# Constants loaded in two parts around the first weight chunk, and the first chunk's low part computed ahead of the tokens' low part

## The chip, the cores and the metric

The kernel runs on one core of a Trainium2 chip. The metric is the device time of one execution in microseconds (us), lower being better. The core has five engines, each with its own instruction queue: TensorE (PE, matrix products), VectorE (DVE), ScalarE (ACT), GpSimd (POOL) and SyncE (SP, which here only starts transfers from HBM). They meet through semaphores. Transfers started by any of them run on the same 16 DMA engines.

## The reference

Two transformer-like blocks run one after the other on 256 tokens of width 1024, batch 1, all in float32. The first lines of the first block are what the change touches: a norm of the tokens, and then one wide product.

```python
def hybrid_layer(x, pre_norm_w, w_in, ...):
    h = rmsnorm(x, pre_norm_w)                  # x: (1, 256, 1024)
    proj = jnp.einsum('bsd,de->bse', h, w_in)   # w_in: (1024, 10256)
    q_a, k_a, v_a, z_a, q_b, ... = jnp.split(proj, IN_OFFSETS, axis=-1)
    o_a = moba_attention(rope(q_a), rope(k_a), v_a)        # causal attention, 8 heads
    o_b = gated_deltanet(q_b, k_b, v_b, g, beta)           # after a width-4 convolution
    merged = sigmoid(gate_a) * (o_a * silu(z_a)) @ w_branch_a + sigmoid(gate_b) * (...) @ w_branch_b
    return x + rmsnorm(merged @ w_out, post_norm_w)

def second_block(x, ...):
    h = x + mixed_attention(rmsnorm(x)) @ w_o
    h = h + moe(rmsnorm(h))                     # top 4 of 32 experts, each 1024 -> 2*1024 -> 1024
    h = h + sigmoid(rmsnorm(h) @ w_ple_gate) * (p @ w_ple_proj)
    return rmsnorm(h, g_final)
```

## The kernel before

The program is one long function. It walks through the reference in stages. At the end of a stage, `Stage.end` (L108) lets PE, ACT, DVE and POOL each drain, raise the semaphore `stage`, and wait until all four have done so. The stages around the change are the first (norm of the tokens, turning them to feature-major) and the second (the product with the first eight chunks of `w_in`).

**Weights come in chunks** of 1024 rows by 512 columns, 2 MB each. `plan` lists them in the order of use. A chunk lies in one of three slots of `ring`, and SP loads it (`load_chunk`, L1752). Chunks 0, 1 and 2 find free slots and are issued without a wait; each later load waits until PE has done the products of the chunk that had the slot before (semaphore `unit`).

**Each factor is split in a high and a low part**, and a product is three products: high by high, high by low, low by high. For a chunk, ACT copies it into the rounded type, which is the high part (`Moves.split`, L385), and raises `split_high`; DVE then subtracts the high part from the chunk, which leaves the low part (L395), and raises `split_low`. PE waits for `split_low` before the first product of a chunk (`weights_there`). Inside the second stage `Moves.ahead` splits chunk g+2 when PE is at chunk g.

**The tokens** `xs` come by one transfer (L1762), the table of constants `cst` (128 partitions by 3032 numbers, 1516 KB) by a second (L1763). The first 128 columns of `cst` are the identity matrix `ident`, with which PE turns tiles; the columns `small` hold the epsilon of the norms among others. `norm_act` (L438, L443) sums the squares of each token and takes the root with that epsilon; `norm_dve` (L451, L457) takes the reciprocal and scales the tokens into `oat`; `turn_pe` (L467) turns them by 16 transposes into four banks of PSUM; `turn_high` (L497) on ACT and `turn_low` (L507) on DVE write the high and the low part of the turned tokens (`ht_r` and `va_r`). Each of the two is eight instructions of 128x256.

**The order around the change** is written out by hand in the block of each engine. ACT waits for `x_in` and for `const_in`, then does the norm, the high part of chunk 0, the high part of the tokens, the high part of chunk 1, and ends the stage. DVE scales, writes the low part of the tokens, then the low part of chunk 0, and ends the stage. PE waits for `const_in` and for the scaled tokens, turns them, and ends the stage. POOL issues its small loads (norm weights, router weights and others), waits for `const_in` and ends the stage. SP does not take part in stages; its first loads are the tokens, the constants, and chunks 0, 1 and 2, in this order.

The rest of the kernel, in this order: the attention of the first block, the gated delta rule, the branch products, the second block's attention, and the experts. The expert part loops over a list of experts; every item streams 12 MB of weights (four loads of `w_gu`, two of `w_dn`) through six slots.

Of the kernel before, what the change touches and what calls it, by code (L numbers as in the profile page):

```python
# [7 lines left out]
P = 128  # L8
# [8 lines left out]
CAP = 64  # L17
# [6 lines left out]
EPS = 1e-6  # L24
# [20 lines left out]
def constants():  # L45

    r, c = np.arange(P)[:, None], np.arange(P)[None, :]
    same = (r // CHUNK) == (c // CHUNK)
    causal = np.where(c <= r, 0.0, NEG)
    parts = {  # L50
        "ident": r == c,
        "ones": np.ones((P, P)),
        "causal": np.concatenate([causal, np.zeros((P, P)), causal], 1),
        "strict": np.concatenate([r < c, np.ones((P, P)), r < c], 1),
        "upto": same & (r <= c),
        "chunk": same,
        "later": r > c,
        "earlier": r < c,
    }
    h, c2 = r % CHUNK, c[:, :CHUNK]  # L60
    parts["tri"] = h <= c2
    parts["eye"] = h == c2
    for s in LEVELS:
        parts[f"level{s}"] = (c2 // s % 2 == 1) & (h // s == c2 // s - 1)
    parts["column"] = np.broadcast_to(c[:, :64] == 31, (P, 64))
    for hh in range(2):
        q = c[:, :8]
        parts[f"rows{hh}"] = r % 32 == q // 4 * HEADS + 4 * hh + q % 4
    rot = np.zeros((P, 32))
    for base in (0, 64):  # L70
        for i in range(16):
            rot[base + 16 + i, i] = -1.0
            rot[base + i, 16 + i] = 1.0
    parts["rot"] = rot
    half = np.arange(P) % 16
    inv1 = np.power(np.float32(500000.0), -half.astype(np.float32) * np.float32(2.0 / 32)).astype(np.float32)
    ang = np.arange(T, dtype=np.float32)[None, :] * inv1[:, None]
    parts["cos"], parts["sin"] = np.cos(ang), np.sin(ang)
    parts["freq"] = np.power(np.float32(10000.0), -(2 * half).astype(np.float32) / np.float32(32))[:, None]
    parts["slots"] = np.broadcast_to(np.arange(CAP * (MAXROUND + 1)), (P, CAP * (MAXROUND + 1)))  # L80
    parts["row"] = np.arange(P)[:, None]
    parts["small"] = np.broadcast_to([EPS, P * EPS, 1.0, CAP, 2.0 * CAP, 3.0 * CAP], (P, 6))
    parts["bsel"] = (r % NEXP == c[:, :NEXP]) & (r < 3 * NEXP)
    at, cols = 0, {}
    for name, a in parts.items():
        cols[name] = (at, at + a.shape[1])
        at += a.shape[1]
    return np.concatenate([np.asarray(a, np.float32) for a in parts.values()], 1), cols
# [25 lines left out]

def hybrid_two_block_kernel(nc, I, out):
    const_np, CC = constants()
    with ExitStack() as ctx:
        def sb(name, shape, dt=F32):
            return ctx.enter_context(nc.sbuf_tensor(name, shape, dt))
# [12 lines left out]
        S = Sems()  # L132
# [10 lines left out]
        cst = sb("cst", [P, const_np.shape[1]])  # L143
# [117 lines left out]
        before_experts = len(plan)  # L261
# [227 lines left out]
        def turn_high(act, dst_r, w_col, b0=0, before=0, heads=False):  # L489

            turned["act"] += before
            for b in range(KD // 2):
                turned["act"] += 1
                act.wait_ge(S["turned"], turned["act"])
                for k in (2 * b, 2 * b + 1):
                    scale = 1.0 if w_col is None else w_col[:, 0:1] if heads else w_col[:, k:k + 1]
                    last = nc.scalar.activation(dst_r[:, k, :], ps[:, b0 + b, (k % 2) * T:(k % 2) * T + T], ACT.Copy, scale=scale)  # L497
                last.then_inc(S["high"], 1)
# [1252 lines left out]
        def _(sp):  # L1751
# [8 lines left out]
                sp.dma_start(c.dst, c.src).then_inc(S[f"chunk_in{c.slot}"], 16)  # L1760

            sp.dma_start(xs[:, :, :], I["x"][0].rearrange("(t p) d -> p t d", p=P)).then_inc(S["x_in"], 16)  # L1762
            sp.dma_start(cst[:, :], I["const"]).then_inc(S["const_in"], 16)  # L1763
            for g in range(before_experts):
                load_chunk(g)

            sp.wait_ge(S["stage"], 4 * 6)
# [80 lines left out]
        def _(pe):  # L1848
            stage = Stage(pe, S["stage"])
            prod = Products(pe)  # L1850
            pe.wait_ge(S["const_in"], 16)
            pe.wait_ge(S["normed"], 1)
            turn_pe(pe, oat_tm, KD)
            stage.end()
# [105 lines left out]
        def _(act):  # L1960
            act_steps[0] = Steps(act, S["act_step"])
            stage = Stage(act, S["stage"])
            moves = Moves(act, 0)
            act.wait_ge(S["x_in"], 16)
            act.wait_ge(S["const_in"], 16)
            norm_act(act, xs, [(0, D)], extra[:, 0, :])
            moves.split(0)
            act.wait_ge(S["w_pre_in"], 16)
            turn_high(act, ht_r, w_pre)
            moves.split(1)  # L1970
            stage.end()
            moves.take(24, lambda i, b: copy_out(act, fm[:, i, :], ps[:, b, 0:T]))
            moves.take(4, lambda i, b: copy_out(act, zb[:, i % 2, BANK * (i // 2):BANK * (i // 2) + BANK], ps[:, b, :]))
            stage.end()
# [85 lines left out]
        def _(dve):  # L2060
            dve_steps[0] = Steps(dve, S["dve_step"])
            stage = Stage(dve, S["stage"])
            moves = Moves(dve, 1)
            norm_dve(dve, xs, [(0, D)], oat_tm)
            dve.wait_ge(S["w_pre_in"], 16)
            turn_low(dve, ht_r, ht_low_r, w_pre)
            moves.split(0)
            stage.end()
            moves.split(1)
            moves.take(24, lambda i, b: copy_out(dve, fm[:, i, :], ps[:, b, 0:T]))  # L2070
# [144 lines left out]
```

## Time and profile before

| | |
|---|---|
| three runs | 1702.73, 1705.94, 1706.21 us; median 1705.94 |
| the profiled execution, its own time | 1697.42 us |
| its span, from first to last instruction | 1695.6 us |
| PE busy | 1525.8 us, 90% |
| mean rate of the DMA engines | 294 GB/s, and about 428 GB/s in the expert part |
| PE's first instruction (transposes) | 18.37 us |
| PE's first product with weights | 30.97 us |

The profiled execution is one execution, and it is 8.5 us shorter than the median of the three timed runs. Numbers of the trace are times inside its span. The profile's page gives each engine's busy time, a picture of the span in 40 slices of 42.4 us each, and the chain of work that ended last. Views by time (timeline, windows) show when an instruction began, how long it took, and in brackets the idle time of its engine just before it and what ended that.

### The profile page before, as it was taken

Reading aid. Unit: us, or ns where it says so; the run is one execution under the profiler, and the core shown is the slowest. Engines: PE = TensorE matmul, PEld = TensorE weight load, DVE = VectorE, ACT = ScalarE, POOL = GpSimd, SP = SyncE. Lnnn points to the kernel's source line nnn. Section 1 sums busy time; section 2 is a strip of 40 time slices with the busy share of each in tenths; the row PEclk is TensorE's granted clock in tenths of the full one; section 3 lists DMA queues with packets and bytes.
Section 4 is the critical chain, followed back from the end, with each engine's and each line's share of the span. In section 5 each row is a group of like instructions: output and inputs, shape, how many; then the busy total and the mean of one; then the engine's idle time right before and its main releaser. Section 6 shows DMA issues by size and latency. Waiting matters only on the chain.

```text
span 1695.6 us, 24438 instructions
## 1 busy us (share of the span) xinstructions
PE 1525.8 (90%) x10051; PEld 893.8 (53%) x10051; DVE 549.5 (32%) x935; ACT 425.3 (25%) x636; POOL 98.4 (6%) x104
## 2 busy tenths in 40 slices
PE   3997897989889878899999999999999999999996
PEld 3985896878676854434443434343333434343335
DVE  4347477456546555312111111111111211111115
ACT  4334355454333431211110111111110111111115
POOL 2004101510000020100000000000000000000000
PEclk9997999999899969899999999999999999999998
DMA  6551351045444125499999999999999999999990
GB/s 218 168 185 45 119 180 51 3 141 178 169 151 150 54 107 232 187 425 428 429 429 427 429 428 429 427 430 428 428 429 428 427 429 430 428 427 431 428 402 25
DMA packets 67828, 498.49 MB, mean 294 GB/s; under 512 B 4512, under 2 KB 6576, under 8 KB 41568
## 3 DMA queue, kind: packets, MB, share of 16 engines
q1 hardware_dynamic: 66336, 494.14, 71.3%
q0 software_dynamic: 1440, 3.60, 0.7%
q8 instruction: 40, 0.66, 0.2%
q14 instruction: 12, 0.10, 0.0%
HBM read 496.67 MB, written 1.05 MB: 294 GB/s over the span
## 4 chain that ended last, share of the span: by engine, by line
DMA 41%; PE 19%; DVE 2%; issue 0%; ACT 0%; SPq 0%; DVEq 0%
DMA ring<-in_w_gu_dram 41%; PE ps L1448 11%; PE ps L1468 2%; PE ps L314 2%; PE ps L1706 1%; PE ps L1476 1%; PE ps L1435 1%; PE ps L1421 0%; PE ps L1462 0%; DVE ring_r L395 0%; PE ps L1518 0%; DVE fm_r L507 0%; DVE ht L483 0%; PE ps L1441 0%; DVE xs L1730 0%
## 5 line engine op out<-in xcount | busy, mean ns | idle before, releaser
L1448 PE MATMUL ps<-ring,zb 128*64 128x512 f32 x2080 | 463.7, 595 | 43.4 <-DMA ring<-in_w_gu_dram 43.4
L1448 PEld LDWEIGHTS ps<-ring,zb 128*64 128x64 f32 x2080 | 144.8, 137 | 343.2 <-issue 247.6
L1468 PE MATMUL ps<-ring,extra 128*64 128x512 f32 x1056 | 233.9, 595 | 0.0
L1681 DVE TENSOR_SCALAR extra<-ps 128x512 f32<-128x512 f32 x33 | 22.8, 692 | 594.2 <-PE ps L1448 594.2
L395 DVE TENSOR_TENSOR ring_r<-ring,ring_r 128x4096 fp32r<-128x4096 f32 (+1 forms) x28 | 122.7, 4387 | 108.4 <-ACT ring_r L385 108.1
L314 PE MATMUL ps<-ht_r,ring_r 128*128 128x256 f32 x768 | 141.1, 286 | 9.3 <-POOLq L111 9.0
L1468 PEld LDWEIGHTS ps<-ring,extra 128*64 128x64 f32 x1056 | 73.1, 137 | 137.3 <-issue 137.3
L1576 ACT ACTIVATE extra<-extra 128x512 f32<-128x512 f32 x33 | 20.8, 631 | 476.2 <-DVE extra L1681 476.2
L385 ACT ACTIVATE ring_r<-ring 128x4096 fp32r<-128x4096 f32 (+1 forms) x32 | 115.1, 3597 | 97.8 <-DMA ring<-in_w_in_dram 59.6
L314 PEld LDWEIGHTS ps<-ht_r,ring_r 128*128 128x128 f32 x768 | 121.9, 195 | 9.8 <-DVEq L111 9.8
L1435 PEld LDWEIGHTS ps<-pick_s,fm 128*128 128x128 bf16 x1632 | 101.2, 166 | 27.5 <-issue 27.5
L314 PE MATMUL ps<-ring_r,ht_r 128*128 128x512 f32 (+1 forms) x320 | 103.0, 399 | 12.8 <-DVE zb_r L2171 5.4
L314 PE MATMUL ps<-va_r,ring_r 128*128 128x256 f32 x384 | 109.8, 286 | 0.0
L1435 PE MATMUL ps<-pick_s,fm 128*128 128x64 bf16 x1632 | 104.9, 226 | 0.6 <-DVE pick_s L1618 0.6
L314 PEld LDWEIGHTS ps<-ring_r,ht_r 128*128 128x128 f32 x320 | 62.4, 195 | 26.2 <-DVE zb_r L2171 5.8
L314 PEld LDWEIGHTS ps<-va_r,ring_r 128*128 128x128 f32 x384 | 75.0, 195 | 0.0
L1582 ACT ACTIVATE extra<-ps 128x512 f32<-128x512 f32 x33 | 19.7, 598 | 219.2 <-PE ps L1468 219.2
L1674 DVE TENSOR_SCALAR extra<-pick_s,route 128x128 f32<-128x128 bf16 x66 | 15.9, 283 | 160.4 <-issue 160.4
L1476 PE MATMUL ps<-extra 64*128 64x512 f32 x264 | 65.6, 615 | 0.8 <-ACT extra L1582 0.8
L326 PE MATMUL ps<-ht_r,ring_r 128*128 128x256 f32 x256 | 53.0, 299 | 0.0
L1576 ACT ACT_TABLE_LOAD x33 | 42.3, 1283 | 9.8 <-DVE wcount L1659 9.2
L390 POOL TENSOR_TENSOR ring_r<-ring,ring_r 128x512 fp32r<-128x512 f32 x32 | 41.7, 1342 | 38.3 <-ACT ring_r L385 38.3
(451 smaller groups left out, 1676.8 us busy)
## 6 DMA issues: line engine op xcount, KB each, us to landing
ring<-in_w_gu_dram SPq DMA_DIRECT2D x130, 2048.0 KB, 24.7
ring<-in_w_dn_dram SPq DMA_DIRECT2D x66, 2048.0 KB, 20.7
ring<-in_w_in_dram SPq DMA_DIRECT2D x23, 2048.0 KB, 9.6
ring<-in_w_branch_a_dram SPq DMA_DIRECT2D x2, 2048.0 KB, 8.3
ring<-in_w_branch_b_dram SPq DMA_DIRECT2D x2, 2048.0 KB, 7.8
ring<-in_w_out_dram SPq DMA_DIRECT2D x2, 2048.0 KB, 9.1
ring<-in_w_o_dram SPq DMA_DIRECT2D x2, 2048.0 KB, 8.5
ring<-in_w_ple_gate_dram SPq DMA_DIRECT2D x2, 2048.0 KB, 24.7
```

The costliest lines, as they stand in the source:

```text
L314: self.last = self.pe.matmul(ps[r0:r0 + rows, bank_of(u), 0:width], lhs(w, x, j), rhs(w, x, j), start=(j == 0 and i == 0), stop=(j == c.k ...
L326: last = self.pe.matmul(ps[:, b, T * (f % 2):T * (f % 2) + T], w[:, j, P * f:P * f + P], x[:, j, :], start=(j == 0 and m == 0), stop=(j == ...
L385: nc.scalar.activation(high_r, c.flat, ACT.Copy).then_inc(S["split_high"], 1)
L390: last = nc.gpsimd.tensor_tensor(low_r[:, a:a + BANK], c.flat[:, a:a + BANK], high_r[:, a:a + BANK].bitcast(F32), ALU.subtract)
L395: self.eng.tensor_tensor(low_r, c.flat, high_r.bitcast(F32), ALU.subtract).then_inc(S["split_low"], 1)
L1435: last = pe.matmul(ps[:, 7, CAP * k:CAP * k + CAP], ub[:, i // NT, i % NT, k:k + KD * (P - 1) + 1:KD], pick_s[:, i % NT, :], start=(i == 0 ...
L1448: last = pe.matmul(ps[64 * (n % 2):64 * (n % 2) + CAP, 4 + n // 2, :], xst[:, k, :], rows[k % 2][:, BANK * n:BANK * n + BANK], start=False ...
L1468: last = pe.matmul(ps[64 * n:64 * n + CAP, 6, :], act_t[:, j, 64 * c:64 * c + CAP], ring[:, 4 + c, D * j + BANK * n:D * j + BANK * n + BAN ...
L1476: last = pe.matmul(ps[:, 2 * t + n, :], pgt[r, P * t:P * t + P], y_sb[r, :], start=False, stop=False, skip_group_check=True)
L1576: nc.scalar.activation(sig, glu, ACT.Sigmoid, scale=1.702).then_inc(S["sig"], 1)
L1582: nc.scalar.activation(y_sb, ps[:, 6, :], ACT.Copy).then_inc(S["y_sb"], 1)
L1681: nc.vector.tensor_scalar(glu, ps[:, 4, :], 7.0, None, ALU.min).then_inc(S["glu"], 1)
```

## The change

The columns `small` move from near the end of the table of constants to right behind `ident`. SP loads the tokens, then only the first 134 columns of the constants (`ident` and `small`, both counted on `x_in`), then chunk 0, then the other 2898 columns (counted on `const_in`), then chunks 1 and 2. ACT and PE wait for `x_in` at 32, not for `const_in`; POOL still waits for `const_in` before it ends the first stage. DVE writes the low part of chunk 0 ahead of the low part of the tokens. ACT ends the first stage ahead of the high part of chunk 1, not behind it.

```diff
@@ constants
         "ident": r == c,
+        "small": np.broadcast_to([EPS, P * EPS, 1.0, CAP, 2.0 * CAP, 3.0 * CAP], (P, 6)),
...
-    parts["small"] = np.broadcast_to([EPS, P * EPS, 1.0, CAP, 2.0 * CAP, 3.0 * CAP], (P, 6))
@@ SP
             sp.dma_start(xs[:, :, :], I["x"][0].rearrange("(t p) d -> p t d", p=P)).then_inc(S["x_in"], 16)
-            sp.dma_start(cst[:, :], I["const"]).then_inc(S["const_in"], 16)
-            for g in range(before_experts):
+            first = CC["small"][1]
+            sp.dma_start(cst[:, 0:first], I["const"][:, 0:first]).then_inc(S["x_in"], 16)
+            load_chunk(0)
+            sp.dma_start(cst[:, first:], I["const"][:, first:]).then_inc(S["const_in"], 16)
+            for g in range(1, before_experts):
                 load_chunk(g)
@@ PE
-            pe.wait_ge(S["const_in"], 16)
+            pe.wait_ge(S["x_in"], 32)
             pe.wait_ge(S["normed"], 1)
@@ ACT
-            act.wait_ge(S["x_in"], 16)
-            act.wait_ge(S["const_in"], 16)
+            act.wait_ge(S["x_in"], 32)
             norm_act(act, xs, [(0, D)], extra[:, 0, :])
             moves.split(0)
             act.wait_ge(S["w_pre_in"], 16)
             turn_high(act, ht_r, w_pre)
+            stage.end()
             moves.split(1)
-            stage.end()
@@ DVE
             norm_dve(dve, xs, [(0, D)], oat_tm)
+            moves.split(0)
             dve.wait_ge(S["w_pre_in"], 16)
             turn_low(dve, ht_r, ht_low_r, w_pre)
-            moves.split(0)
             stage.end()
```

On ACT's queue, at the start of the program, the semaphores on which each instruction waits stand in brackets; lines with - are of the kernel before, lines with + of the changed one. The table load is one that the first function of the norm needs.

```order
-L438 ACT_TABLE_LOAD [waits const_in]
+L438 ACT_TABLE_LOAD
 L438 ACTIVATE extra,ssq<-xs 128x1024 [waits x_in]
 L438 ACTIVATE extra,ssq<-xs 128x1024 [waits act_step]
...
 L497 ACTIVATE ht_r<-ps,cols 128x256
-L385 ACTIVATE ring_r<-ring 128x4096 [waits chunk_in0]
-L385 ACTIVATE ring_r<-ring 128x4096 [waits chunk_in1,stage]
+L385 ACTIVATE ring_r<-ring 128x4096 [waits chunk_in0,stage]
+L385 ACTIVATE ring_r<-ring 128x4096 [waits chunk_in1]
```

The table load waited for the constants and now waits for nothing, and the wait for the stage moved from the high part of chunk 2 to that of chunk 1 (`chunk_in0` is the semaphore of slot 0, which holds chunk 1; chunk 0 lies in slot 2).

On DVE's queue, at the start of the program, after the scaling of the tokens (`oat<-xs`), `va_r` is the low part of the tokens and `ring_r` a part of a chunk.

```order
 L451 RECIPROCAL ssq<-rsd 128x2 [waits rms_root]
 L457 TENSOR_SCALAR oat<-xs,ssq 128x1024 [waits dve_step]
 L457 TENSOR_SCALAR oat<-xs,ssq 128x1024
+L395 TENSOR_TENSOR ring_r<-ring,ring_r 128x4096 [waits split_high]
 L507 SCALAR_TENSOR_TENSOR va_r<-ps,cols,ht_r 128x256 [waits high,w_pre_in]
...
 L507 SCALAR_TENSOR_TENSOR va_r<-ps,cols,ht_r 128x256
-L395 TENSOR_TENSOR ring_r<-ring,ring_r 128x4096 [waits split_high]
 L395 TENSOR_TENSOR ring_r<-ring,ring_r 128x4096 [waits split_high,stage]
```

The low part of chunk 0 moved ahead of the eight instructions that write the tokens' low part.

On SP's queue, at the start, its loads.

```order
 L1762 DMA xs<-in_x_dram 128x2x1024
-L1763 DMA cst<-in_const_dram 128x3032
-L1760 DMA ring<-in_w_in_dram 128x8x512 x3
+L1764 DMA cst<-in_const_dram 128x134
+L1760 DMA ring<-in_w_in_dram 128x8x512
+L1766 DMA cst<-in_const_dram 128x2898
+L1760 DMA ring<-in_w_in_dram 128x8x512 x2
```

One load became two, and chunk 0 moved ahead of the larger of them.

## Rows read from the trace of the kernel before

**Rows 1.** The page: the span in 40 slices, tenths of busy time, and rates.

```profile
PE   3997897989889878899999999999999999999996
...
GB/s 218 168 185 45 119 180 51 3 141 178 169 151 150 54 107 232 187 425 428 429 429 427 429 428 429 427 430 428 428 429 428 427 429 430 428 427 431 428 402 25
```

**Rows 2.** Timeline of PE, 0 to 31 us: start, duration, instruction, count, idle before.

```profile
18.37 3.65 PE L467 MATMUL ps<-cst,oat 128*128 128x128 f32 x16 [18.37 <-DVE oat L457]
30.97 0.55 PE L314 MATMUL ps<-ht_r,ring_r 128*128 128x256 f32 x1 [8.95 <-POOLq L111]
```

**Rows 3.** Timeline of DVE, 0 to 40 us.

```profile
16.61 0.17 DVE L451 RECIPROCAL ssq<-rsd 128x2 f32<-128x2 f32 x1 [16.49 <-ACT rsd L443]
16.81 1.41 DVE L457 TENSOR_SCALAR oat<-xs,ssq 128x1024 f32<-128x1024 f32 x2
23.26 3.23 DVE L507 SCALAR_TENSOR_TENSOR va_r<-ps,cols,ht_r 128x256 fp32r<-128x256 f32 x8 [5.04 <-ACT ht_r L497]
26.41 4.42 DVE L395 TENSOR_TENSOR ring_r<-ring,ring_r 128x4096 fp32r<-128x4096 f32 x1
31.03 8.76 DVE L395 TENSOR_TENSOR ring_r<-ring,ring_r 128x4096 fp32r<-128x4096 f32 x2 [0.21 <-POOLq L111]
```

**Rows 4.** Timeline of ACT, 0 to 35 us.

```profile
11.34 1.28 ACT L438 ACT_TABLE_LOAD   x1 [11.34 <-DMA cst<-in_const_dram]
12.64 1.06 ACT L438 ACTIVATE extra<-xs 128x1024 f32<-128x1024 f32 x1
...
16.28 0.30 ACT L443 ACTIVATE rsd<-ssq,cst 128x2 f32<-128x2 f32 x1
18.81 3.62 ACT L385 ACTIVATE ring_r<-ring 128x4096 fp32r<-128x4096 f32 x1 [2.23 <-DMA ring<-in_w_in_dram]
22.34 3.01 ACT L497 ACTIVATE ht_r<-ps,cols 128x256 fp32r<-128x256 f32 x8
25.19 3.66 ACT L385 ACTIVATE ring_r<-ring 128x4096 fp32r<-128x4096 f32 x1
30.90 3.62 ACT L385 ACTIVATE ring_r<-ring 128x4096 fp32r<-128x4096 f32 x1 [2.05 <-DVEq L111]
```

**Rows 5.** DMA issues: tile, queue, count, KB each, us to landing.

```profile
cst<-in_const_dram SPq DMA_DIRECT2D x1, 1516.0 KB, 10.0
...
xs<-in_x_dram SPq DMA_DIRECT2D x1, 1024.0 KB, 5.1
...
hsc<-in_dt_bias_dram POOLq DMA_DIRECT2D x2, 1.0 KB, 7.2
```

**Rows 6.** Timeline of SP: the first two issues, and that of chunk 3.

```profile
0.72 0.46 SPq L1762 DMA_DIRECT2D xs<-in_x_dram  x1
1.24 0.46 SPq L1763 DMA_DIRECT2D cst<-in_const_dram  x1
...
45.20 0.54 SPq L1760 DMA_DIRECT2D ring<-in_w_in_dram  x1
```

**Rows 7.** Windows: us, five engines' busy us (instructions), PEclk, DMA share, GB/s.

```profile
0.00:6.00 6.00, 0.00 (x0) 0.00 (x0) 0.02 (x1) 0.00 (x0) 4.97 (x13) 1.00 0.67 240
0.00:11.00 11.00, 0.00 (x0) 0.00 (x0) 0.02 (x1) 0.00 (x0) 9.97 (x23) 1.00 0.78 268
...
0.00:13.00 13.00, 0.00 (x0) 0.00 (x0) 0.02 (x1) 1.64 (x2) 10.45 (x23) 1.00 0.83 276
0.00:14.00 14.00, 0.00 (x0) 0.00 (x0) 0.02 (x1) 2.61 (x4) 10.45 (x23) 1.00 0.85 281
0.00:15.00 15.00, 0.00 (x0) 0.00 (x0) 0.02 (x1) 3.60 (x6) 10.45 (x23) 1.00 0.86 286
0.00:19.00 19.00, 0.63 (x3) 0.66 (x4) 1.60 (x4) 5.35 (x8) 10.45 (x23) 1.00 0.90 303
```

**Rows 8.** Windows of the second stage, and the end of the first loads.

```profile
28.00:30.00 2.00, 0.00 (x0) 0.00 (x0) 2.00 (x1) 0.85 (x1) 0.00 (x0) 1.00 0.05 17
...
31.00:36.40 5.40, 5.40 (x25) 5.40 (x26) 5.37 (x2) 3.52 (x1) 0.00 (x0) 1.00 0.00 0
36.40:45.00 8.60, 8.60 (x73) 8.60 (x72) 3.73 (x2) 0.77 (x2) 0.00 (x0) 1.00 0.01 2
45.00:57.00 12.00, 12.00 (x102) 12.00 (x101) 0.42 (x1) 3.03 (x1) 0.00 (x0) 1.00 0.50 176
```

**Rows 9.** PE's waits, 31 to 1640 us: us in total, times, longest.

```profile
PE ps L1448 <- DMA ring<-in_w_gu_dram: 43.4, 53, 1.3
PE ps L1161 <- POOL ring L1076: 13.5, 5, 10.6
```

**Rows 10.** The chain of waits in the expert part: start, us, what.

```profile
869.77 3.68 PE ps L1448 x16
873.60 25.47 DMA ring<-in_w_gu_dram
899.11 3.68 PE ps L1448 x16
```

## The prediction

> **What bounds the kernel now.** I read the page first, for where the kernel is short of work. Its picture of the span [rows 1] has PE at nine tenths or so nearly everywhere, but only three tenths in the first slice, and from the eighteenth slice on the DMA engines move about 428 GB/s without a break: the expert part is a stream of weights. The change touches nothing of that stream. It touches the first slice, so the next view is the timeline of each engine over the first 31 us.
>
> PE [rows 2] does nothing until 18.37, turns the tokens for 3.65 us, and stands again until 30.97, when the first product with weights begins. From there I walk back. What is last before 30.97 is the low part of chunk 0 on DVE, 26.41 to 30.83 [rows 3]; the drain and the semaphore of the stage add 0.14. In front of it DVE wrote the low part of the tokens from 23.26 on. This waited for ACT's high part of the tokens, which began at 22.34, and that stood behind the high part of chunk 0, 18.81 to 22.43 [rows 4]. ACT had waited 2.23 us for chunk 0 to land. So the last wait is the landing of chunk 0 at 18.81, and 12.16 us of work lie between it and the first product. Had the chunk come sooner, the norm would have been next: ACT starts it at 11.34, when the constants land [rows 4], though the tokens had landed at 0.72 + 5.1 = 5.8 [rows 5, 6].
>
> **The change, part by part.** The three parts are the transfers, the waits at the start, and the order on DVE and ACT.
>
> *When the norm starts.* It now needs the tokens and 134 columns of constants, 67 KB. The tokens land at 5.8. The 67 KB (0.07 MB) follow in the same queue; in the first 11 us the engines moved 268 GB/s, so 0.3 us: 6.1. Bounds: not before 5.8; and at most what a tiny load of this stretch took from issue to landing, 7.2 us [rows 5], from an issue at 1.24: 8.4. I take 6.1, since the constants follow the tokens with no gap now. From ACT's start to the root's end it took 16.28 + 0.30 - 11.34 = 5.24 us, of which the first 1.28 are a table load. By the order that load waited for the constants, and in the changed kernel waits for nothing, so it runs in the idle time ahead. The norm on ACT ends at 6.1 + 3.96 = 10.1. DVE's scaling ends and PE begins to turn 18.37 - 16.58 = 1.79 later, at 11.9, and has turned at 15.5 [rows 2 to 4].
>
> *When chunk 0 lands.* Before, 4.70 MB (tokens 1.05, constants 1.55, chunk 2.10) stood in the queue up to its end; now 3.22 MB. The table of windows [rows 7] gives what had been moved in all by a time: 303 x 19 us = 5.76 MB at 19.0, so some 5.7 at the landing at 18.81, which is 1.0 MB over what stood ahead. These are POOL's small loads and the part of later transfers that was already moved. At the landing of the constants (11.24 by rows 5 and 6) it is 268 x 11 = 2.95 MB, 3.0 at the landing, over 2.60: 0.4 more. So chunk 0 should land when 3.22 + 0.4 to 3.22 + 1.0 MB have been moved, 3.6 to 4.2 MB: 276 x 13 = 3.59, 281 x 14 = 3.93, 286 x 15 = 4.29, that is 13.0 to 14.8. A lower end comes from the rate: from 15 to 19 us, when POOL's small loads were over, 5.76 - 4.29 = 1.47 MB went by in 4 us, 368 GB/s. At that rate the 2.17 MB behind the tokens need 5.9 us: 11.7. I take 13.6: inside the reckoning by bytes, a little under its middle because chunk rows seem to go no slower than the constants did. Bounds 11.7 and 14.8.
>
> *From there to the first product.* ACT is free at 10.1 and waits for the chunk: 3.62 to the high part, 17.2. DVE, free since about 11.8, starts the low part of the chunk at once, 4.42 less some 0.1 of overlap with what follows: 21.6. ACT meanwhile writes the high part of the tokens, 17.1 to 20.1; PE had turned them at 15.5, so nothing waits there. DVE then writes their low part: 26.41 - 23.26 = 3.15 us, for eight at 0.4 each, here no longer paced by ACT: 24.8. With 0.14 to PE the first product begins at 24.9. From the landing that is 11.3 us where it was 12.16: the new order on DVE is worth 0.8 by itself, because DVE no longer stands idle while ACT begins the tokens' high part. So 30.97 - 24.9 = **6.0 us earlier**: 5.2 from the landing and 0.8 from the order. With the bounds of the landing it is 4.8 to 7.9.
>
> *Is anything else late at 24.9?* POOL ends the stage only when the rest of the constants is there. By then the same bytes have gone by as when chunk 0 landed before, so by 18.8: 6 us of cover. If that cover were gone, each us would be paid in full.
>
> *ACT's stage end ahead of chunk 1.* The high part of chunk 1 now starts at 24.9 where it started at 25.19; all first loads had landed by 28, as the rate falls to 17 GB/s in the window 28 to 30 [rows 8]. ACT writes the high parts of chunks 1 and 2 from 24.9 to 32.2, DVE their low parts from 28.5 to 37.4. PE needs chunk 1 after four units: before, it began at 30.97 and took until about 45.0, 14.1 us [rows 8], so now at 39.0. It is ready at about 33, 6 us early. Chunk 2 is needed 11.5 us later and has 13 us. The first copies out of PSUM come at 37.4 on DVE, 12.5 us after PE's start where it was 8.8; PE has eight banks and comes to the ninth unit only after 25 us. This edit costs nothing, and by itself brings nothing, as ACT was done at 28.85 and the stage at 30.9.
>
> *One transfer more on SP.* 0.52 us of issue [rows 6], ahead of chunk 0 no more than before, since the first part takes the place of the whole.
>
> *The clock of PE.* The windows [rows 8] show 25 matmuls in 5.40 us after the start, 216 ns each, and then 73 in 8.60, 118 ns each: TensorE at the lower of its two levels (1.2 GHz) and then at the upper (2.4 GHz), although the column of the granted clock reads 1.00 in both. It had stood for 8.95 us; now it stands from 15.5 to 24.9, 9.4 us. I expect the same slow start, give or take 1 us.
>
> *Does the gain reach the end?* Everything behind is released by work, not by time: each chunk from 3 on is loaded when PE has finished a chunk, and PE waits for no transfer between 31 us and the expert part; the largest wait on DMA is 43.4 us in 53 waits inside that part, the next on any engine 13.5 on POOL [rows 9]. The expert items take 29.34 us each (869.77 to 899.11) [rows 10], set by the stream, and the stream starts when the code before it lets it. So the 6.0 us are kept: span 1689.6, own time of the profiled execution 1697.42 - 6.0 = 1691.4. The three runs have a median of 1705.94, 8.5 above that execution; the shift is the same for both, so on the scale of the runs **1699.9**.
>
> **A rule of the skill against the rows.** Tokens and constants, 2.60 MB, took until 11.24 from a first issue at 0.72: 10.5 us [rows 5, 6]. The Trainium skill, page "DMA: Bandwidth & Descriptors", the section that splits a transfer's time into a fixed and a variable part, gives about 2.0 us and then bytes at 436 GB/s. That would make it 8.0 us, an estimate by that page, and the trace does not agree; by it chunk 0 would now land at 0.72 + 2.0 + 7.4 = 10.1. By it the whole gain would be 9.6 us, since the landing at 10.1 meets an ACT that is just free.
>
> **The rivals.**
>
> *The first loads run faster than I reckon.* Suppose chunk 0, with no constants in between, goes at the stream's 428 GB/s [rows 1]. Then the 2.17 MB behind the tokens take 5.1 us and land at 10.9, when ACT is just free. The first product begins 11.3 us later, at 22.2: 8.8 us gained, 1697.1. The Trainium skill's page above points further this way. For it speaks that the constants' stretch, 6 to 11 us, moved 1.51 MB in 5 us, 301 GB/s, the slowest of all. Against it, that POOL's small loads run in just that stretch whatever SP loads.
>
> *The first stage is held by POOL.* If the rest of the constants is overtaken by chunks 1 and 2, it lands with the last of them at about 28, POOL ends the stage then, and PE starts at 28.2: a gain of 2.8, 1703.2. For it: at the landing of chunk 0 before, up to 1.0 MB of other bytes had been moved already, so transfers do overlap. Against: 1.0 MB is far from the 4.2 of two chunks.
>
> *The gain is given back.* A chunk that is not ready would stop PE in the second stage. It would need chunk 1 to come 6 us later than I have it for the whole gain to go: 1705.9. The slack above speaks against it.
>
> *Slower.* The stream of the expert part runs at another rate. The part has about 28 items at 29.34 us that wait for it; 0.22 us more for each takes the whole 6 us, and 0.45 more makes the kernel 6 to 7 us slower: 1712. Deciding point: 29.56 us for an item. For it: the three runs and the profiled one lie between 1697 and 1706, and no other part is long enough to give that. Against: neighbouring items agree to some hundredths, and nothing about these loads is changed.
>
> *The change does not do what it says* is only possible for the part of the table load; if it stayed behind the wait, the norm would end at 11.3, still ahead of the chunk at 13.6, and nothing would change.
>
> **How the numbers follow.** Chances: the forecast 0.64 (with its bounds 4.8 to 7.9: 1698.0 to 1701.1, and 1696.5 to 1703 with the spread of the runs), the faster loads 0.09, POOL 0.10, given back 0.10, slower 0.07. Of this kernel a measurement can tell about 0.2%, 3.4 us, from no change. Faster by more than that: the first two and a little of the others' spread, 0.75. Within it: POOL and the given back, less what spreads out of them, 0.18. Slower: 0.07. For the range I leave out half of the faster loads and the slower case with part of the given back: 1696 to 1705.
>
> **What would show it right or wrong.** In the changed profile the table load should stand in ACT's first 2 us and the first square at 6.1 (5.8 to 8.4). The high part of chunk 0 should start at 13.6 (11.7 to 14.8) after a wait for the DMA, DVE's low part 3.6 us behind it, PE's first product at 24.9 released by DVE's stage end and not by POOL's, and 25 or so slow matmuls behind it. Chunk 3's load should be issued at 39, not 45.2 [rows 6]. Every later landmark, such as the first wait for `w_gu`, should come 6 us earlier. If PE starts at 24.9 but the landmarks are not earlier, the step on what follows is wrong; if PE starts late, the step on the transfers or on POOL; if the items' period is not 29.3, the difference is not of this change.

## The result, and the profile after

The changed kernel takes 1686.57 us, the median of 8 runs (1684.82 to 1696.76); the kernel before, run beside it, 1702.43 us, the median of 8 (1696.71 to 1706.21). The ratio is 0.9916, with a 95% interval from 0.9895 to 0.9937. That is 15.9 us less by the medians where 6.0 were forecast, and the time lies below the range of the prediction. Its profiled execution took 1686.58 us, 10.8 less than that of before, with a span of 1684.7 us.

Two places of the trace hold nearly all of these 10.8 us. The first is the one that the prediction spoke of. Timelines of the changed kernel over the first 30 us (start, duration, instruction, count, idle before and what ended it) follow, ACT first, then DVE and PE.

```profile
0.72 1.28 ACT L438 ACT_TABLE_LOAD   x1 [0.72 <-PEq L2206]
5.94 1.06 ACT L438 ACTIVATE extra<-xs 128x1024 f32<-128x1024 f32 x1 [3.94 <-DMA cst<-in_const_dram]
...
9.58 0.29 ACT L443 ACTIVATE rsd<-ssq,cst 128x2 f32<-128x2 f32 x1
14.29 3.62 ACT L385 ACTIVATE ring_r<-ring 128x4096 fp32r<-128x4096 f32 x1 [4.41 <-DMA ring<-in_w_in_dram]
17.81 3.01 ACT L497 ACTIVATE ht_r<-ps,cols 128x256 fp32r<-128x256 f32 x8
...
17.94 4.43 DVE L395 TENSOR_TENSOR ring_r<-ring,ring_r 128x4096 fp32r<-128x4096 f32 x1 [6.41 <-ACT ring_r L385]
22.28 3.22 DVE L507 SCALAR_TENSOR_TENSOR va_r<-ps,cols,ht_r 128x256 fp32r<-128x256 f32 x8
...
11.68 3.29 PE L467 MATMUL ps<-cst,oat 128*128 128x128 f32 x16 [11.68 <-DVE oat L457]
25.59 0.58 PE L314 MATMUL ps<-ht_r,ring_r 128*128 128x256 f32 x1 [10.62 <-DVEq L111]
```

They answer to [rows 2 to 4]. The table load runs at 0.72 and no longer behind the constants. Chunk 0 is there at 14.29 and no longer at 18.81, DVE does the chunk's low part first, and PE's first product comes at 25.59 and not at 30.97: 5.4 us earlier.

The second place was not in the prediction at all. SP issues the load of `w_ple_proj` when the sixth stage ends and the first loads of experts when the seventh ends, so the two issues bracket the seventh stage, the stick-breaking attention of the second block. The first fence has them in the kernel before, the second in the changed one.

```profile
584.32 0.33 SPq L1768 DMA_DIRECT2D fm<-in_w_ple_proj_dram  x1
625.06 0.81 SPq L1771 DMA_DIRECT2D ring<-in_w_gu_dram  x2
```

```profile
579.45 0.33 SPq L1771 DMA_DIRECT2D fm<-in_w_ple_proj_dram  x1
614.27 0.81 SPq L1774 DMA_DIRECT2D ring<-in_w_gu_dram  x2
```

The stage takes 40.74 us before and 34.82 after. At its start the changed kernel is 4.9 us ahead, at its end 10.8. The clock tells most of it. These are windows of five us (columns as in [rows 7]), of before and then of after:

```profile
605.00:610.00 5.00, 3.20 (x18) 2.66 (x18) 4.83 (x9) 1.57 (x3) 3.52 (x4) 1.00 0.00 0
610.00:615.00 5.00, 3.06 (x18) 2.66 (x16) 3.92 (x10) 1.51 (x3) 0.90 (x1) 0.84 0.00 0
615.00:620.00 5.00, 5.00 (x25) 5.00 (x25) 1.44 (x4) 0.00 (x0) 0.00 (x0) 0.50 0.00 0
```

```profile
600.00:605.00 5.00, 3.24 (x19) 2.52 (x18) 4.79 (x10) 1.38 (x4) 3.70 (x3) 1.00 0.00 0
605.00:610.00 5.00, 3.79 (x30) 3.58 (x31) 4.10 (x10) 1.35 (x3) 0.00 (x0) 1.00 0.00 0
610.00:614.00 4.00, 2.89 (x26) 2.75 (x25) 1.55 (x4) 0.00 (x0) 0.00 (x0) 1.00 0.00 0
```

In both kernels the clock has been at the upper level (2.4 GHz) since the fourth head's products, from about 603 before and 598 after. Before, TensorE is granted half of it (1.2 GHz) again from about 613 on; after, it stays at the upper level until about 615, when the stage is over. Then, at about 613 before and 607 after, come 48 products (L1170 to L1172). The first of their rows and the last, of before and then of after:

```profile
613.31 0.56 PE L1170 MATMUL ps<-va,ring 128*128 128x64 f32 x2 [1.21 <-DVE ring L1317]
...
623.05 0.63 PE L1172 MATMUL ps<-va,ring 128*128 128x64 f32 x2
```

```profile
607.35 0.41 PE L1170 MATMUL ps<-va,ring 128*128 128x64 f32 x2 [1.21 <-DVE ring L1317]
...
612.50 0.39 PE L1172 MATMUL ps<-va,ring 128*128 128x64 f32 x2
```

From the first to the last row that is 9.74 us and 5.15 us: 4.6 us for the same products. What went ahead of them also differs. On the way there PE waits for POOL, which multiplies each head's table with the constant `strict`. First of before, then of after, one POOL row of the eight and one PE row:

```profile
605.79 1.37 POOL L1076 TENSOR_TENSOR ring<-ring,cst 128x384 f32<-128x384 f32 x1 [0.49 <-DVE ring L1308]
...
607.22 0.70 PE L1161 MATMUL ps<-ring,cst 128*128 128x256 f32 x2 [0.72 <-POOL ring L1076]
```

```profile
600.25 1.23 POOL L1076 TENSOR_TENSOR ring<-ring,cst 128x384 f32<-128x384 f32 x1 [0.49 <-DVE ring L1308]
...
601.54 0.70 PE L1161 MATMUL ps<-ring,cst 128*128 128x256 f32 x2 [0.58 <-POOL ring L1076]
```

POOL's product takes 1.37 us before and 1.23 after, though the instruction, its shapes and its types are the same. A head takes 1.87 us and 1.73 us, and PE stands 0.72 or 0.58 us of it. The same holds for two of POOL's three other products with a constant: L762 took 753 ns on average and takes 664, the rotation (L1832) 1482 and takes 1304. The fourth, L748, has the constant as its first operand and the factors of `bd`, each repeated, as its second; it stayed at 1904 and 1909. POOL's split of the chunks, which reads no constant, stayed at 1342 and 1339.

So the first theory, A, was this: putting the six columns `small` behind `ident` moved every constant between there and its old place by 24 bytes, this made POOL's products with a constant shorter, and the closer spacing of PE's work kept the clock up. The rivals: B, that the earlier start of everything shifts how the clock's falls meet the work; C, that it is the chance of single runs.

### The profile page after: what moved, and what is told of

The parts are those of the page before. It is cut to its first block, busy times and chain, and to the rows that moved or that the text cites. A ratio compares the mean times of both kernels' runs of the same rounds, so it can differ in the third digit from the quotient of the medians.

```text
span 1684.7 us, 24438 instructions
## 1 busy us (share of the span) xinstructions
PE 1522.3 (90%) x10051; PEld 890.1 (53%) x10051; DVE 547.3 (32%) x935; ACT 425.2 (25%) x636; POOL 94.7 (6%) x104
## 4 chain that ended last, share of the span: by engine, by line
DMA 41%; PE 20%; DVE 1%; issue 0%; ACT 0%; SPq 0%; DVEq 0%
DMA ring<-in_w_gu_dram 41%; PE ps L1448 11%; PE ps L1468 3%; PE ps L314 2%; PE ps L1706 1%; PE ps L1435 1%; PE ps L1476 1%; PE ps L1421 0%; PE ps L1462 0%; DVE ring_r L395 0%; PE ps L1518 0%; DVE ht L483 0%; DVE fm_r L507 0%; PE ps L1441 0%; DVE xs L1730 0%
## 5 line engine op out<-in xcount | busy, mean ns | idle before, releaser
L1468 PE MATMUL ps<-ring,extra 128*64 128x512 f32 x1056 | 235.6, 599 | 0.0
L1468 PEld LDWEIGHTS ps<-ring,extra 128*64 128x64 f32 x1056 | 73.4, 137 | 138.6 <-issue 138.6
L314 PEld LDWEIGHTS ps<-ht_r,ring_r 128*128 128x128 f32 x768 | 122.1, 195 | 11.3 <-DVEq L111 11.3
L1674 DVE TENSOR_SCALAR extra<-pick_s,route 128x128 f32<-128x128 bf16 x66 | 15.9, 283 | 160.2 <-issue 160.2
```

The costliest lines, as they stand in the source:

```text
L314: self.last = self.pe.matmul(ps[r0:r0 + rows, bank_of(u), 0:width], lhs(w, x, j), rhs(w, x, j), start=(j == 0 and i == 0), stop=(j == c.k ...
L1468: last = pe.matmul(ps[64 * n:64 * n + CAP, 6, :], act_t[:, j, 64 * c:64 * c + CAP], ring[:, 4 + c, D * j + BANK * n:D * j + BANK * n + BAN ...
```

## The experiments

### The move of the table alone, the loads alone, the order on DVE alone, and one constant alone

The first kernel takes the kernel before and moves only the columns.

```diff
         "ident": r == c,
+        "small": np.broadcast_to([EPS, P * EPS, 1.0, CAP, 2.0 * CAP, 3.0 * CAP], (P, 6)),
...
-    parts["small"] = np.broadcast_to([EPS, P * EPS, 1.0, CAP, 2.0 * CAP, 3.0 * CAP], (P, 6))
```

> The kernel before with only the table of constants re-ordered: the six columns small stand behind ident, so every column between them and the old place of small lies 24 bytes further on. Loads, waits and order as before. Theory A (places): POOL's products with a constant take 1.23 us instead of 1.37 in the stick-breaking stage (L1076), 0.66 instead of 0.75 at L762, 1.30 instead of 1.48 in the rotation, TensorE's clock does not fall near 612 us, and the time falls by the part of the gain that the first stage does not give, 5 to 10 us: 1692 to 1697. Theory B (when the work starts decides the clock): nothing changes, 1702. Theory C (chance of the runs): 1702 too, with POOL's times as before.

The second is the changed kernel with 122 more columns behind `small`, so that the constants stand 512 bytes further than before and not 24.

```diff
         "small": np.broadcast_to([EPS, P * EPS, 1.0, CAP, 2.0 * CAP, 3.0 * CAP], (P, 6)),
+        "gap": np.zeros((P, 122)),
...
+    parts["gap6"] = np.zeros((P, 6))
```

> The changed kernel, but with the constants behind small moved by 128 columns (512 bytes) and not by 6, so that they lie as before modulo 512 bytes. Loads, waits and order as in the changed kernel. Theory A (places): POOL's times are those of before (1.37 us at L1076), the clock falls near 607 us, and only the 5.4 us of the first stage are gained: about 1697. Theory B (the earlier start decides the clock): as fast as the changed kernel, 1687.

The third is the kernel before with the order on DVE.

```diff
             norm_dve(dve, xs, [(0, D)], oat_tm)
+            moves.split(0)
             dve.wait_ge(S["w_pre_in"], 16)
             turn_low(dve, ht_r, ht_low_r, w_pre)
-            moves.split(0)
```

> The kernel before with one edit: DVE writes the low part of chunk 0 ahead of the low part of the tokens. Both theories: PE's first product 0.8 us earlier, at 30.2, the total 0.8 us shorter or not to be told from before, 1701.6. If the time of the start decides the clock (theory B), it may move by several us in either direction.

The fourth is the kernel before with the strict mask alone moved by 24 bytes, and all behind it, the tensors behind the table too, by 64.

```diff
         "causal": np.concatenate([causal, np.zeros((P, P)), causal], 1),
+        "gap6": np.zeros((P, 6)),
         "strict": np.concatenate([r < c, np.ones((P, P)), r < c], 1),
+        "gap10": np.zeros((P, 10)),
         "upto": same & (r <= c),
```

> The kernel before with the table changed so that the strict mask alone lies 24 bytes off its place modulo 64 bytes (six zero columns ahead of it, ten behind it). Theory A: only L1076 becomes faster, 1.23 instead of 1.37 us, L762 and the rotation stay, and the clock no longer falls near 612 us: 5 to 6 us gained, 1697. If L1076 is faster and the clock falls all the same, the pace of POOL is not what holds the clock. Theory B: nothing changes, 1702.

Measured, beside 35 runs of the kernel before with a median of 1704.74:

| kernel | median, runs | ratio, 95% interval | mean of L1076, ns | seventh stage, us |
|---|---|---|---|---|
| table alone | 1692.65, 12 | 0.9936 [0.9909, 0.9962] | 1236 | 34.83 |
| loads and order, old places | 1697.44, 12 | 0.9967 [0.9942, 0.9992] | 1371 | 40.84 |
| order on DVE alone | 1700.64, 12 | 0.9990 [0.9967, 1.0014] | 1369 | 40.77 |
| strict mask alone | 1692.46, 12 | 0.9943 [0.9921, 0.9965] | 1235 | 34.83 |

The seventh stage is the time between the two issues of SP shown above. It has two values and nothing between: 40.7 to 40.8 us with the old place of the mask, 34.8 with the new one, whether work starts 5 us earlier or not. That is against B, by which the table alone should change nothing and the loads with the old places should have the whole gain. It is against C too. The strict mask alone, with no edit to any instruction, load or wait, gives as much as the whole table. In that run L762 takes 755 ns as before, and the median is that of the whole table all the same (1692.46 and 1692.65), so no gain from the other constants shows in the time.

The order on DVE alone did what was reckoned: in its profile the chunk is there at 18.30 and PE's first product comes at 29.60, so 11.3 us behind it and not 12.16. The total can't be told from before.

```profile
18.30 3.62 ACT L385 ACTIVATE ring_r<-ring 128x4096 fp32r<-128x4096 f32 x1 [1.58 <-DMA ring<-in_w_in_dram]
...
29.60 0.58 PE L314 MATMUL ps<-ht_r,ring_r 128*128 128x256 f32 x1 [7.43 <-DVEq L111]
```

### Moves of other sizes

The kernel before with zero columns in four places: the strict mask 32 bytes off its place modulo 64, the level masks 8 bytes, the cosines 16.

```diff
+        "gap8": np.zeros((P, 8)),
         "strict": np.concatenate([r < c, np.ones((P, P)), r < c], 1),
+        "gap8b": np.zeros((P, 8)),
...
+    parts["gap2"] = np.zeros((P, 2))
     for s in LEVELS:
...
+    parts["gap14"] = np.zeros((P, 14))
     parts["column"] = np.broadcast_to(c[:, :64] == 31, (P, 64))
...
+    parts["gap4"] = np.zeros((P, 4))
     parts["cos"], parts["sin"] = np.cos(ang), np.sin(ang)
+    parts["gap12"] = np.zeros((P, 12))
```

> The kernel before with zero columns put in the table, so that the strict mask lies 32 bytes off its place modulo 64, the level masks 8 bytes off, and the rotation's cosines 16 bytes off. It asks of what size a move must be for POOL's product to be the shorter one. If only the place modulo 64 bytes counts, all three are shorter (L1076 1.23, L762 0.66, rotation 1.30 us) and the time is that of the strict-mask run, 1692; if 32 bytes is the grain, L1076 stays at 1.37 and the time at 1700 or over, while the other two are shorter; if a move has to be by 24 bytes, none is.

Median 1702.2 of 8 runs, ratio 1.0008 [0.9988, 1.0029]: no change. By groups of POOL's instructions (busy us, mean ns, then idle time before them):

```profile
L768 POOL TENSOR_TENSOR ring<-ring,cst 128x256 f32<-128x256 f32 x24 | 15.3, 665 | 12.4 <-DVE ring L980 6.9 <-PE ps L829 5.0 <-DVE ring L984 0.5
L1082 POOL TENSOR_TENSOR ring<-ring,cst 128x384 f32<-128x384 f32 x8 | 11.0, 1370 | 12.1 <-DVE ring L1314 12.1
L1838 POOL TENSOR_TENSOR extra<-fm,cst 32x512 f32<-32x512 f32 x4 | 5.8, 1484 | 114.0 <-DVEq L117 114.0
```

The lines are L762, L1076 and L1832 of the kernel before, moved by the edit. A move by 8 bytes makes the product shorter, as that by 24 did; moves by 16, 32 and 512 bytes do not. The moves by 8, 16 and 32 bytes were each tried on one of three products only, with the other operand where it was. Why the place matters was not found. The seventh stage takes 40.64 us here, as with the mask at its old place. The run also splits the gain by place: L762 is shorter here by 12% and the total is not.

### Is it the pace of POOL, or the clock?

The kernel before with all constants at their old places. PE does the first product of each of the last four heads twice; the second overwrites the first.

```diff
                 pe.wait_ge(S["masked_sp"], h + 1)
+                if h >= 4:
+                    pe.matmul(b[:, 0:T], con("later"), sp[:, 0:T], start=True, stop=True, skip_group_check=True)
                 pe.matmul(b[:, 0:T], con("later"), sp[:, 0:T], start=True, stop=False, skip_group_check=True)
```

> The kernel before, all constants at their old places, with one product more for each of the last four heads in the stick-breaking stage, ahead of the three real ones (the first of them done twice; the second time overwrites it). POOL's masking stays at 1.37 us a head and sets the pace. If the fall of TensorE's clock at 612 us comes from PE standing idle for 0.72 us in each 1.87 us, the extra product of about 0.4 us keeps it up: the 48 products of L1170 to L1172 take 0.11 us each and not 0.21, and the stage is shorter by 4 to 5 us although PE has more to do: 1697 or below. If the clock falls for another reason, nothing changes or it is 0.2 us longer, 1702.

Median 1695.99 of 10 runs beside 1701.86 of before (23 runs); ratio 0.9963 [0.9946, 0.9980]. PE has more work, and the kernel is faster. POOL's product still takes 1369 ns and a head 1.87 us, but PE now stands 0.29 us of it, and the clock stays up. Rows of PE, and the window that answers to the one of before in which the clock had fallen:

```profile
614.21 0.70 PE L1161 MATMUL ps<-ring,cst 128*128 128x256 f32 x2 [0.29 <-POOL ring L1076]
...
618.86 0.41 PE L1171 MATMUL ps<-va,ring 128*128 128x64 f32 x2 [1.21 <-DVE ring L1318]
...
620.00:625.00 5.00, 4.40 (x40) 4.26 (x39) 2.55 (x6) 0.00 (x0) 0.00 (x0) 1.00 0.00 0
```

The seventh stage takes 36.33 us: 4.4 less than before with POOL no faster, so by the clock, and 1.5 more than with the shorter product. POOL's pace by itself can be reckoned, as an estimate, at eight heads less one by 0.14 us, 1.0 us; most of the rest is the extra product of the last head, 0.4 us that stand on the path.

The Trainium skill, page "TensorE: Matmul & The Clock Gate", in its part on the "warmup" mystery, says that the default state is the throttled one and that activity of the engine is what releases it. This run agrees: four products more, of about 0.5 us each at most, and the stage is 4.4 us shorter.

### The mask put back in the changed kernel, and the tokens first

The changed kernel with the strict mask alone at a multiple of 64 bytes again.

```diff
+        "gap10": np.zeros((P, 10)),
         "strict": np.concatenate([r < c, np.ones((P, P)), r < c], 1),
+        "gap6": np.zeros((P, 6)),
```

> The changed kernel with the strict mask alone back at a place that is a multiple of 64 bytes, all other constants where the change has them or 64 bytes on. If the mask's place is what the prediction missed, L1076 takes 1.37 us again, the stage from the load of w_ple_proj to the first load of experts takes 40.8 us and not 34.8, and the time is that of the changed loads alone, 1695 to 1697, though L762 and the rotation keep their shorter times. If the other constants hold a part of it, it lies between that and 1687.

Beside it the changed kernel itself.

> The changed kernel once more, on the same chip as the next one and e8: 1687, with a second profile.

And a version meant to beat both. In the changed kernel the tokens are turned at 15.0 us and the chunk lands at 14.3, so both are there at once, but ACT stands from 9.9 to 14.3. Here ACT and DVE write the tokens' part first and beside PE's transposes. It ran twice, the second time beside the changed kernel.

```diff
             norm_act(act, xs, [(0, D)], extra[:, 0, :])
-            moves.split(0)
             act.wait_ge(S["w_pre_in"], 16)
             turn_high(act, ht_r, w_pre)
+            moves.split(0)
             stage.end()
...
-            moves.split(0)
             dve.wait_ge(S["w_pre_in"], 16)
             turn_low(dve, ht_r, ht_low_r, w_pre)
+            moves.split(0)
             stage.end()
```

> The changed kernel with the old order of the two parts on ACT and DVE and beyond: both write the tokens' part first (they are turned at 15 us, the chunk lands at 14.3) and then chunk 0's part. Expected: ACT's high part of the tokens 12.5 to 15.8, the chunk's high part to 19.4, DVE's low part of the tokens beside it, the chunk's low part to 23.8, PE's first product at 23.9 instead of 25.6: 1.7 us gained, 1685. If the order on DVE were worth its 0.8 us by itself in the changed kernel, it would be slower, 1688.

> The changed kernel with the tokens' part ahead of chunk 0's on ACT and DVE, again, to be set against the changed kernel run beside it. Its first product came 1.1 us earlier (24.49 against 25.59), so 1 us shorter if that is all: 1686. If it is slower by a us or more, the clock in the stages up to 370 us is what differs.

| kernel | median, runs | ratio, 95% interval | seventh stage, us |
|---|---|---|---|
| strict mask put back | 1695.55, 12 | 0.9978 [0.9959, 0.9996] | 40.72 |
| changed kernel again | 1687.84, 6 | 0.9925 [0.9898, 0.9953] | 34.84 |
| tokens first, first time | 1688.83, 6 | 0.9922 [0.9901, 0.9944] | 34.84 |
| tokens first, again | 1684.74, 6 | 0.9904 [0.9882, 0.9926] | 34.83 |

With the mask put back the stage takes 40.72 us again, and the kernel is at 1695.55, near the 1697.44 of the loads with all old places. Taking 24 bytes away costs 7.7 us by the medians, with all loads and orders of the changed kernel in place, and with L762 and the rotation still at 661 and 1302 ns.

Tokens first brings PE's first product to 24.41 (24.49 the first time), where 23.9 was expected; ACT had to wait for the transposes until 13.0:

```profile
12.97 3.33 ACT L497 ACTIVATE ht_r<-ps,cols 128x256 fp32r<-128x256 f32 x8 [2.99 <-PE ps L467]
16.20 3.61 ACT L385 ACTIVATE ring_r<-ring 128x4096 fp32r<-128x4096 f32 x1
...
24.41 0.55 PE L314 MATMUL ps<-ht_r,ring_r 128*128 128x256 f32 x1 [8.98 <-POOLq L111]
```

It beats the kernel before in both sets. The changed kernel it beats by 3.1 us in the runs beside each other, but the intervals overlap and in its first set (1688.83) it was not faster than the changed kernel had been (1686.57). That it is faster than the changed kernel is not shown, though its first product comes 1.2 us earlier than the 25.59 of the changed kernel's first profile.

### The kernel before again

> The kernel before once more, for its profile: its runs lie in two groups, near 1697 and near 1707 us. Theory A: in a run of the second group TensorE's clock falls earlier in the stick-breaking stage or in one more stretch, and the 9 us lie there. Rival: they lie in the expert stream, with items of 29.7 instead of 29.37 us.

> The same kernel again, with the same expectation, so that one of the two profiles may be of the slower group.

1697.31 and 1698.75 us: both of the faster group, like the first profile, with the seventh stage at 40.80 and 40.85 us. So no run of this kernel near 1707 was profiled. Two things on record say that the clock is what differs.

The first is the mean granted clock of every run. In the set of 23 runs that stood beside the last experiments, the five from 1696.15 to 1698.52 us all have 0.965, and the seven from 1706.16 to 1707.40 have 0.958 or 0.959. An estimate from these numbers: 0.007 of some 1700 us is about 12 us of full clock, where the runs differ by 10.

The second is the profile of the kernel with the doubled products, of a run at 1700.01. Up to the seventh stage that kernel is the kernel before, instruction by instruction, yet it begins this stage at 589.45 and not at 584.32. From 274 to 282 us it is granted the lower level where the first profile of the kernel before has the upper for most of the time. Windows of the kernel before, then of this one:

```profile
274.00:278.00 4.00, 4.00 (x46) 2.50 (x39) 0.90 (x4) 0.51 (x1) 0.00 (x0) 0.81 0.00 0
278.00:282.00 4.00, 4.00 (x52) 3.06 (x52) 3.00 (x6) 3.94 (x8) 0.49 (x1) 1.00 0.01 2
```

```profile
274.00:278.00 4.00, 4.00 (x34) 2.46 (x27) 0.42 (x1) 0.00 (x0) 0.00 (x0) 0.50 0.00 0
278.00:282.00 4.00, 4.00 (x21) 2.28 (x21) 1.17 (x4) 3.33 (x7) 0.00 (x0) 0.50 0.01 2
```

The kernel with the other moves shows the same at another place. In a run at 1701.89 us it is even with the kernel before at the end of the seventh stage (625.15 and 625.06), and its clock falls at about 712 us, where it stays up in the kernel before. The load of `w_dn` behind it is issued at 723.93 and not at 718.72, 5 us later. Windows of the first and then of the second:

```profile
712.00:716.00 4.00, 4.00 (x6) 1.47 (x5) 0.05 (x1) 0.00 (x0) 0.00 (x0) 0.59 0.83 356
716.00:720.00 4.00, 4.00 (x10) 1.06 (x10) 0.00 (x0) 0.38 (x1) 0.00 (x0) 0.50 0.00 0
```

```profile
712.00:716.00 4.00, 4.00 (x15) 1.53 (x15) 0.00 (x0) 0.38 (x1) 0.00 (x0) 1.00 0.77 328
716.00:720.00 4.00, 4.00 (x22) 1.38 (x20) 0.90 (x4) 0.00 (x0) 0.00 (x0) 1.00 0.30 57
```

From about 890 us on, the items of the stream come every 29.3 to 29.4 us in every profile in which they were read. The rival of a slower stream has no row that speaks for it. Why one run has such a stretch and another has not is open.

## Why the prediction was wrong

By its own steps:

- **When the norm starts.** Forecast 6.1, measured 5.94; the table load at 0.72, ahead of the wait, as the order of instructions had shown. Right.
- **When chunk 0 lands.** Forecast 13.6, bounds 11.7 to 14.8; measured 14.29. Inside the bounds, and 0.7 late: the middle of the reckoning by bytes would have been nearer than the value drawn down from it. The first rival (10.9) fell. What spoke for it was also misread: 301 GB/s from 6 to 11 us is not the slowest stretch of all, since its own rows have 240 from 0 to 6. The Trainium skill, page "DMA: Bandwidth & Descriptors", in its part on the anatomy of one DMA, fits about 2.0 us and then bytes at 436 GB/s to single transfers that GpSimd issues. The estimate of 10.1 by that fit, here for three transfers of SP in a row, does not agree with the changed trace, which has the chunk 4.2 us later.
- **From there to the first product.** Forecast 11.3 us; measured 25.59 - 14.29 = 11.30, and 11.30 in the run with the order alone. Right.
- **POOL's end of the stage.** Forecast by 18.8 that the rest of the constants is there. They were issued at 2.45 and took 16.1 us, 18.55, and PE was released by DVE at 25.59. Right, and the rival fell.
- **First product.** Forecast 24.9, 6.0 us gained; measured 25.59, 5.4 gained. The next load, of chunk 3, was issued at 40.0 where 39 was said. The slow start of the clock came as forecast: the lower level up to about 31.5, 5.9 us from the first product where it was 5.4.
- **"Does the gain reach the end?"** The 5.4 us did: they are 4.9 at the sixth stage's end. But this step took the rest of the kernel to be untouched, and there it failed. The edit that moves `small` was never costed: it stood in the sum at nothing, without a reason. The part on the change spoke of three things, transfers, waits and order, and left the fourth out: that every constant between two places of a table gets a new address, and that some 570 us later something reads them. The wait in question stood in [rows 9]: 13.5 us of PE on POOL's L1076, read only as too small to matter. With the new places, the seventh stage became 5.9 us shorter, 4.6 to 4.9 of it by TensorE's clock and the rest by POOL.
- **The median.** 5.4 + 5.9 = 11.3, of which the profiles keep 10.8; between lie small losses and gains elsewhere (the first item of experts has its 32 products of L1468 in 8.71 us, which took 7.02). On the scale of the runs a second step failed: "the shift is the same for both". The prediction added 8.5 us for the way from the profiled execution to the median. In the changed kernel the two are the same, 1686.58 and 1686.57. Of the 13.3 us between the forecast 1699.9 and the measured 1686.57, 4.8 are the profile's (6.0 forecast, 10.8 measured) and 8.5 are this shift. Part of it was the small sample: the three runs of before had a median of 1705.94, the eight have 1702.43. The medians of eight differ by 15.9. By the experiments, the table gives 12.1 and the loads with the order 7.3 of medians, where the profiles have 5.9 and 5.4. Runs of one kernel fall in groups some 5 us apart, and the edits also changed how many fell into the longer ones: the kernel before has 21 of 35 runs above 1703, the strict mask alone none of 12 above 1697.5. That these groups differ by longer stretches at the lower clock is what the granted clock of the runs and the two profiles above say. Why the edits make such stretches rarer, and so how the remaining 4 to 5 us come about, is open.

The range failed for these two reasons. It took in bounds for every term that it had, and the spread of three runs; no term could have reached 1686.57. Either miss alone would have put the time below 1696: 1705.94 - 10.8 = 1695.1, and 1697.42 - 6.0 = 1691.4.

## What to carry to other kernels

A change to a table's layout is a change to every instruction that reads the table. Cost it as one: list its readers, and compare their mean durations in the two traces before anything else. Where an engine waits for short stretches at a steady pace and TensorE has long work behind them, a tenth of a us in the pacing instruction can decide the level of TensorE's clock for the work right behind them, here 48 products; useless products that fill its idle time may be worth more than they cost. That the rest is untouched has to be checked on addresses too; an unchanged order of instructions does not show it. And the distance from one profiled run to a median is a term of the forecast too: it has to be measured on more than three runs, and it need not stay the same.

## What the runs showed of the hardware

- GpSimd's product of two float32 operands in SBUF can depend on where the constant lies, as it does in three of the four products here that read one: with the constant at a multiple of 64 bytes 1372 ns for 128x384, and 1235 ns when it is moved by 24 bytes; 754 and 664 for 128x256; 1482 and 1304 for 32x512. Moves by 8 and 24 bytes shorten it; by 16, 32 and 512 they do not (8, 16 and 32 tried on one product each). The fourth, L748, stayed at 1904 and 1909 ns. VectorE reads the same mask at L1317, eight instructions in 3.83 us before and after.
- TensorE's clock fell to 1.2 GHz at about 613 us while PE was standing for 0.72 us of each 1.87; it stayed at 2.4 GHz in the same stretch with 0.58 of 1.73 and with 0.29 of 1.87.
- The same instructions can meet a longer stretch at 1.2 GHz in one run than in another: 5 us at about 274 to 282 us in one profile, and 0.965 against 0.958 of mean granted clock between runs 10 us apart.
- In the two windows after PE's first product [rows 8] the granted clock read 1.00 while products took 216 ns and then 118, so that column missed a stretch at the lower level; in the changed kernel it reads 0.50 from 28 to 30 us, where the products are as slow.
- One edit of 24 bytes in a table was worth 5.9 us in the stage that reads it, and by the medians 12 us of 1700 in the kernel before and 8 in the changed one.
